# First expert's rows gathered with the 0/1 matrix as stationary operand, its second pass moved ahead of five tiles' transposes, and second rows staged for every expert

**Profiler page.** How to read it: one execution, slowest core, us unless ns; L and a number is a source line. 1 busy time by engine, 2 the same in 40 slices (tenths; PEclk the granted TensorE clock), 3 DMA queues, 4 the chain that set the end, 5 groups by cost and what they waited for, 6 DMA issues and landing times. The chain is left out here.

```text
span 587.5 us, 8130 instructions
## 1 busy us (share of the span) xinstructions
PE 496.4 (84%) x2958; PEld 250.5 (43%) x2959; DVE 226.3 (39%) x542; ACT 146.5 (25%) x281; POOL 111.0 (19%) x185
## 2 busy tenths in 40 slices
PE   1769979999879999987979998897887898797864
PEld 1225569664579544667433332233232223232221
DVE  2689964999941203743521100011010010000086
ACT  3546862720238300330110100101000000001042
POOL 2000511988920124105000000000000000000341
PEclk9998989999979999975879999999889879999988
DMA  8990140738499960206999985679999999999832
GB/s 296 344 393 12 34 164 2 280 136 321 149 374 328 373 252 0 108 2 249 423 415 417 395 322 208 257 287 386 425 419 423 424 421 422 423 421 419 275 133 108
DMA packets 38147, 165.10 MB, mean 281 GB/s; under 512 B 2760, under 2 KB 3528, under 8 KB 32352
## 3 DMA queue, kind: packets, MB, share of 16 engines
q1 hardware_dynamic: 31408, 146.32, 63.1%
q10 hardware_dynamic: 4288, 10.33, 4.6%
q0 software_dynamic: 2416, 7.98, 3.8%
HBM read 153.28 MB, written 11.34 MB: 280 GB/s over the span
## 5 line engine op out<-in xcount | busy, mean ns | idle before, releaser
L706 PE MATMUL psum<-arena 128*64 128x512 f32 x672 | 160.4, 633 | 18.6 <-DVE arena L1510 11.2
L706 PEld LDWEIGHTS psum<-arena 128*64 128x64 f32 x672 | 52.4, 145 | 115.2 <-issue 109.0
L719 PE MATMUL psum<-arena 128*64 128x512 f32 x336 | 80.9, 625 | 18.2 <-ACTq L1038 14.5
L1515 DVE TENSOR_TENSOR arena<-arena,psum 128x256 f32<-128x256 f32 x21 | 8.8, 421 | 186.9 <-ACT arena L1011 186.9
L1765 POOL DMA_INDIRECT arena<-sorted_outputs,src_u x6 | 5.7, 953 | 278.9 <-DMA sorted_outputs<-arena 277.3
L719 PEld LDWEIGHTS psum<-arena 128*64 128x64 f32 x336 | 26.4, 144 | 66.2 <-issue 66.2
L1011 ACT ACTIVATE arena<-psum 128x256 f32<-128x256 f32 x21 | 8.0, 383 | 149.5 <-PE psum L706 149.5
L635 PE MATMUL psum<-arena 128*128 128x512 f32 x96 | 41.5, 592 | 0.0
L635 PEld LDWEIGHTS psum<-arena 128*128 128x128 f32 x96 | 18.2, 190 | 22.3 <-issue 22.0
L505 PE MATMUL psum<-arena 128*128 128x388 f32 x64 | 24.0, 524 | 0.8 <-ACT arena L874 0.8
L463 PE MATMUL psum<-arena 128*2 128x512 f32 x64 | 15.9, 644 | 9.7 <-DMA arena<-in_w_mod 9.7
(11 more groups left out here) (315 smaller groups left out, 651.3 us busy)
## 6 DMA issues: line engine op xcount, KB each, us to landing
arena<-in_w_gate SPq DMA_DIRECT2D x16, 2048.0 KB, 15.1
arena<-in_w_up SPq DMA_DIRECT2D x16, 2048.0 KB, 19.9
arena<-in_w_down SPq DMA_DIRECT2D x16, 2048.0 KB, 17.9
arena<-in_w_mod SPq DMA_DIRECT2D x12, 2048.0 KB, 15.1
arena<-in_w_in SPq DMA_DIRECT2D x3, 2048.0 KB, 18.8
sorted_outputs<-arena ACTq DMA_DIRECT2D x38, 128.0 KB, 7.6
arena<-in_w_out SPq DMA_DIRECT2D x2, 2048.0 KB, 14.4
arena<-modulation_rows ACTq DMA_DIRECT2D x3, 1024.0 KB, 10.3
```

The costliest lines, as they stand in the source:

```text
L706: last = mm(bank[0][HALF * t:HALF * t + HALF, :], xs[:, k, :], gu[:, :, k, t * 256:t * 256 + 256], start=(k == 0), stop=(k == KD - 1))
L719: last = mm(bank[4][HALF * h:HALF * h + HALF, :], hiddenT[:, s * P + t * HALF:s * P + t * HALF + HALF], dn[:, 2 * t + s, h * 512:h * 512 + ...
```

**Starting point.**

| | us |
|---|---|
| median of 3 runs | 586.64 (584.04 to 589.21) |
| the profiled execution | 589.38, span 587.5 |
| TensorE busy | 496.4 (84%) |
| VectorE busy | 226.3 (39%) |
| ScalarE busy | 146.5 (25%) |
| DMA | 165.10 MB, mean 281 GB/s |

**Reference program.**

```python
def _moe(h, router_w, router_b, w_gate, w_up, w_down):
    scores = jax.nn.sigmoid((h @ router_w).astype(jnp.float32))
    ...
    expert = g[:, None] * EXPERTS_PER_GROUP + loc        # two experts of each token
    w = jnp.take_along_axis(scores, expert, axis=1)
    w = w / jnp.sum(w, axis=-1, keepdims=True)
    gates = jnp.sum(jax.nn.one_hot(expert, N_EXPERTS, dtype=jnp.float32) * w[..., None], axis=1)
    hg = jnp.einsum('td,edf->tef', h, w_gate)            # 1024 x 512 per expert
    hu = jnp.einsum('td,edf->tef', h, w_up)
    act = jax.nn.silu(hg) * hu * gates[..., None].astype(h.dtype)
    return jnp.einsum('tef,efd->td', act, w_down)        # 512 x 1024 per expert
```

**Modification.**

- The gather of the first 64 rows is turned round. Before, `h2` was the stationary operand (128 columns) and `places` the moving one (64 columns), in 24 matmuls that gave the rows already transposed. After, `places` is stationary and `h2` moves, in 12 matmuls of 256 columns; ScalarE and VectorE copy the result to `first_rows`, TensorE transposes it in four steps, and both copy it to `xs`.
- Of the six tiles of sorted rows only the first is transposed ahead of the first expert's second pass, and it is put before the transposes of `onehots`; the other five come after that pass. The first turn of each expert loop is unrolled for this, and the pairs of PSUM banks for the tiles change.
- `xs` has two sides. The second 64 rows of every expert are staged into side 1 ahead of the branch, whether the expert has that many or not.
- SyncE issues the second expert's weight loads before it waits for the scatter and reads the sorted rows back; the third expert's gate weights no longer wait for the tiles' transposes, its up and down weights still do.
- Some semaphores are merged into others (not shown), and `hTs` is shorter.

```diff
@@ -46,9 +46,11 @@
 PAIRS = 2 * NT * P
 HALF = 64
 SORTED = PAIRS + 2 * P
+READ = PAIRS + P + HALF
 SETS = 3
 PASSES = 6
 OUT_BANK = (4, 5, 6, 7, 0, 1)
+SORT_BANK = ((4, 5), (6, 7), (3, 5), (6, 7), (3, 5), (6, 7))
 UNIT = 4096
 EPS = 1e-6
 PI = 3.141592653589793
@@ -159,8 +161,9 @@
         h2 = view(slot(6), NT, D)
         h2T = view(F + 3072, KD, NT * P)
         hsr = view(slot(7), 6, D)
-        hTs = view(F + 3072, KD, SORTED)
-        xs = view(F + 11264, KD, HALF)
+        hTs = view(F + 3072, KD, READ)
+        xs = view(F + 10752, 2, KD, HALF)
+        first_rows = view(F + 12544, 512)
         hiddenT = view(F + 11776, 256)
         sg = view(F + 12032, 256)
         hidden = view(F + 12288, 256)
@@ -386,18 +389,20 @@
             sp.wait_ge(S("fin_done"), 1)
             load_gate_up(0, 0)
             load_down(0, 0)
-            for t in range(6):
-                if t == 0:
-                    sp.wait_ge(S("tok_sent"), 16 * 6)
-                sp.dma_start(hsr[:, t, :], hsd[t * P:(t + 1) * P, :]).then_inc(S(f"hs_in{t}"), 16)
             sp.wait_ge(S("unit_used"), 15)
             load_gate_up(1, 1)
             sp.wait_ge(S("yt_done"), 4)
             sp.wait_ge(S("modd_in5"), 16)
             load_down(1, 1)
+            sp.wait_ge(S("tok_sent"), 16 * 6)
+            for t in range(6):
+                sp.dma_start(hsr[:, t, :], hsd[t * P:(t + 1) * P, :]).then_inc(S(f"hs_in{t}"), 16)
+            sp.wait_ge(S("first_ready"), 1)
+            sp.wait_ge(S("onehots_done"), 1)
+            sp.wait_ge(S("pad_sent"), 48)
+            sp.dma_start(expert_weights(2)[0][:, 0], wg[:, 2, :, :]).then_inc(S("gu_in2"), 16)
             sp.wait_ge(S("hs_ready"), 12)
-            sp.wait_ge(S("pad_sent"), 48)
-            load_gate_up(2, 2)
+            sp.dma_start(expert_weights(2)[0][:, 1], wu[:, 2, :, :]).then_inc(S("gu_in2"), 16)
             load_down(2, 2)
             for e in range(SETS, NE):
                 reload(e % SETS, e)
...
@@ -688,14 +692,14 @@
                         pe.wait_ge(S("hs_copied_a") if h == 0 else S("hs_copied_v"), t - 1)
                     for kk in range(4):
                         k = 4 * h + kk
-                        last = tr(bank[4 + 2 * (t % 2) + h][:, kk * P:(kk + 1) * P],
+                        last = tr(bank[SORT_BANK[t][h]][:, kk * P:(kk + 1) * P],
                                   hsr[:, t, :].rearrange("p (q k) -> p k q", k=KD)[:, k, :], ident[:, :])
                     last.then_inc(S("hs_ready"), 1)
 
             pe.wait_ge(S("exp_done"), 1)
             pe.wait_ge(S("mrow_done"), 8)
 
-            def gate_up(j, at, fresh):
+            def gate_up(j, at, fresh, side=0):
 
                 gu = expert_weights(j)[0]
                 pe.wait_ge(S("x_staged"), at + 1)
@@ -703,7 +707,7 @@
                     pe.wait_ge(S(f"gu_in{j}"), fresh * 32)
                 for k in range(KD):
                     for t in range(2):
-                        last = mm(bank[0][HALF * t:HALF * t + HALF, :], xs[:, k, :],
+                        last = mm(bank[0][HALF * t:HALF * t + HALF, :], xs[:, side, k, :],
                                   gu[:, :, k, t * 256:t * 256 + 256], start=(k == 0), stop=(k == KD - 1))
                 last.then_inc(S("gated"), 1)
 
@@ -738,13 +742,22 @@
                 pe.sem_inc(S("crossed"), PASSES - done)
                 pe.sem_inc(S("downed"), PASSES - done)
 
-            def expert_rest(j, e, use):
+            def other_sorted_columns():
+                pe.wait_ge(S("late_copied"), 2)
+                for t in range(1, 6):
+                    sorted_columns(t)
+                pe.wait_ge(S("hs_copied_a"), 6)
+                pe.wait_ge(S("hs_copied_v"), 6)
+
+            def expert_rest(j, e, use, is_first=False):
 
                 n = pe.value_load(n_i[0:1, bass.ds(e, 1)], min_val=0, max_val=NT * P)
                 with pe.If(n > HALF):
-                    gate_up(j, turn(1, e), None)
+                    gate_up(j, turn(1, e), None, 1)
                     down(j, use + 1, turn(1, e), turn(0, e))
                     transposes(turn(1, e))
+                    if is_first:
+                        other_sorted_columns()
                     with pe.If(n > P):
                         gate_up(j, turn(2, e), None)
                         down(j, use + 1, turn(2, e), turn(1, e))
@@ -759,39 +772,49 @@
                     with pe.Else():
                         skipped(e, 2)
                 with pe.Else():
+                    if is_first:
+                        other_sorted_columns()
                     skipped(e, 1)
 
             pe.sem_inc(S("downed"), 1)
             pe.wait_ge(S("placed"), 1)
-            for k in range(KD):
-                for t in range(NT):
-                    last = mm(bank[2][:, k * HALF:k * HALF + HALF],
-                              h2[:, t, :].rearrange("p (q k) -> p k q", k=KD)[:, k, :], places[:, t, :],
-                              start=(t == 0), stop=(t == NT - 1))
+            for t in range(NT):
+                for b in range(2):
+                    for h in range(2):
+                        k = 4 * h + 2 * b
+                        last = mm(bank[2 + 3 * b][HALF * h:HALF * h + HALF, 0:256], places[:, t, :],
+                                  h2[:, t, :].rearrange("p (q k) -> p k q", k=KD)[:, k:k + 2, :],
+                                  start=(t == 0), stop=(t == NT - 1))
+            last.then_inc(S("first_ready"), 1)
+            pe.wait_ge(S("first_held"), 2)
+            for kk in range(4):
+                last = tr(bank[1 - kk // 2][:, kk % 2 * P:kk % 2 * P + P], first_rows[:, kk * P:kk * P + P], ident[:, :])
             last.then_inc(S("first_sorted"), 1)
+            pe.wait_ge(S("first_staged"), 1)
             gate_up(0, 0, 1)
+            sorted_columns(0)
             pe.wait_ge(S("onehots_done"), 1)
             for i in range(2 * NT):
                 last = tr(bank[1 + 2 * (i // 4)][:, (i % 4) * P:(i % 4) * P + P], onehots[:, i // NT, i % NT, :],
                           ident[:, :])
             last.then_inc(S("late_ready"), 1)
-            sorted_columns(0)
             transposes(0)
-            for t in range(1, 6):
-                sorted_columns(t)
             pe.wait_ge(S("int_done"), 1)
-            pe.wait_ge(S("hs_copied_a"), 6)
-            pe.wait_ge(S("hs_copied_v"), 6)
-            with pe.Fori(0, 5) as i:
+
+            def three_experts(i):
                 for j in range(SETS):
                     e = i * SETS + j
-                    expert_rest(j, e, i)
+                    expert_rest(j, e, i, is_first=(isinstance(e, int) and e == 0))
                     if j == 2:
                         down(j, i + 1, turn(PASSES, e), turn(PASSES - 1, e))
                     gate_up((j + 1) % SETS, turn(0, e + 1), i + (j + 1) // SETS + 1)
                     if j < 2:
                         down(j, i + 1, turn(PASSES, e), turn(PASSES - 1, e))
                     transposes(turn(0, e + 1))
+
+            three_experts(0)
+            with pe.Fori(1, 5) as i:
+                three_experts(i)
             expert_rest(0, LAST, 5)
             down(0, 6, turn(PASSES, LAST), turn(PASSES - 1, LAST))
             pe.wait_ge(S("late_copied"), 2)
...
@@ -999,22 +1022,29 @@
             row_half(7)
             A(warm[:, 0:1], epsc[:, :], ACT.Silu)
 
+            act.wait_ge(S("first_ready"), 1)
+            A(first_rows[:, 0:256], bank[2][:, 0:256], ACT.Copy).then_inc(S("first_held"), 1)
+            act.wait_ge(S("first_sorted"), 1)
+            A(xs[:, 0].rearrange("p (h k) j -> p h k j", h=2)[:, :, 0:2, :],
+              bank[1][:, 0:256].rearrange("p (k h j) -> p h k j", k=2, h=2), ACT.Copy).then_inc(S("first_staged"), 1)
+
+            def gate(at):
+
+                act.wait_ge(S("gated"), at + 1)
+                A(sg[:, :], bank[0][:, 0:256], ACT.Silu).then_inc(S("silued"), 1)
+
+            def sorted_copy(t):
+                act.wait_ge(S("hs_ready"), 2 * t + 1)
+                A(hTs[:, 0:4, t * P:(t + 1) * P], bank[SORT_BANK[t][0]][:, :].rearrange("p (a b) -> p a b", a=4),
+                  ACT.Copy).then_inc(S("hs_copied_a"), 1)
+
+            gate(0)
+            sorted_copy(0)
             act.wait_ge(S("late_ready"), 1)
             for i in range(2):
                 n = 4 - 2 * i
                 A(late_T.rearrange("p a t c -> p (a t c)")[:, 512 * i:512 * i + n * P], bank[1 + 2 * i][:, 0:n * P],
                   ACT.Copy).then_inc(S("late_copied"), 1)
-
-            def gate(at):
-
-                act.wait_ge(S("gated"), at + 1)
-                A(sg[:, :], bank[0][:, 0:256], ACT.Silu).then_inc(S("silued"), 1)
-
-            gate(0)
-            for t in range(6):
-                act.wait_ge(S("hs_ready"), 2 * t + 1)
-                A(hTs[:, 0:4, t * P:(t + 1) * P], bank[4 + 2 * (t % 2)][:, :].rearrange("p (a b) -> p a b", a=4),
-                  ACT.Copy).then_inc(S("hs_copied_a"), 1)
 
             act.wait_ge(S("int_done"), 1)
```

(101 more changed lines are left out.)

**Outcome.** The kernel now needs 2.6% more time.

| | before | changed | ratio |
|---|---|---|---|
| median of 10 runs each, us | 586.22 (579.5 to 590.12) | 599.12 (594.76 to 602.7) | 1.0259, 95% interval 1.0209 to 1.0309 |
| profiled execution, us | 589.38, span 587.5 | 602.67, span 600.9 | |

A forecast was written before the change was run, and what follows sets the result against it. TensorE's own work was to set the pace where the change acts, beside the weight stream from 386 us on. A gain of about 5.5 us, plus 1.45, less 1, gave about 6 us: 580.5 us, range 575.5 to 586.5.

The forecast's parts named there:

- no transfer ends a wait where the change acts: Where the change acts, TensorE was said to be paced by its own work, its clock and short chains through VectorE.
- took 1 us off: Allowance of 1 us for the second expert's 6.3 MB moving during the scatter and the sorted rows coming later.
- this way of ending on the other side: Read-back over 10 us late, TensorE idle for its first tile, two gate passes at low clock: 593 us; slower 0.07.
- The turned gather: Gathering the first 64 rows: 24 records of 256 columns at the low clock, 5.3 us instead of 11.69.
- copies and transposes: After the gather, before the first pass: two rounds of copies and four transposes, estimated to add 2.7 us.
- From second pass to second expert: Gate 7.1, down and transposes 3.8, five tiles 4.6, copying and branching 3.3: 18.8 us before the second expert.
- Two terms of the clock: First pass kept at 9.89 us; second expert's gate pass put at 9.8 rather than 7.09 us, giving back 2.7.
- The staged second rows: Staging the second rows ahead of the branch was to remove the 1.45 us wait at 374.12.
- a gain of about 8: Start of the second expert: about 306 us instead of 314.21, before 2.7 us is given back by its slower gate pass.
- what is gained early moves the end by as much: Gains before 386 us were to move the whole weight stream, and the end, by about as much.

**Why the prediction was wrong.**

The prediction was 580.5 us, about 6 us faster; the kernel took 599.1 instead of 586.2, about 13 us slower.

**Main cause: the second expert's weights, issued ahead of the read-back of the sorted rows.** The forecast held that no transfer ends a wait where the change acts, and took 1 us off for these 6.3 MB moving while tokens are scattered. This is the step that failed: a transfer did end a wait, of 10.1 us, and the early weights cost about 12 us. The scatter (3.1 MB, GpSimd's queue) and the weights share the same DMA engines, whose share in those 15 us rose from 0.54 to 1.00. The read-back of the sorted rows waits for the whole scatter: it was issued 15.9 us after the last scatter instead of 4.5, and TensorE, whose first pass had become shorter, stood 10.1 us idle for the first tile of these rows. With the read-back put first again and all else of the change left, the kernel took 586.6 us (ratio 1.003). With the old order of the tiles and no unrolled code, it took 596.6 us with the early weights and 584.6 without. So in both orders the early weights cost about 12 us. The early weights were not needed either: with the read-back first, they were issued at 276.1 us, and the second expert's pass began at 299.3 with no wait for weights.

The Trainium skill, "DMA: Bandwidth & Descriptors", section "Queues, rings and completion order", says that each DMA engine goes round between the queues that have work, packet by packet. The trace agrees: from 272 to 278 us of the changed kernel the scatter's queue got 319 packets through and the weights' queue 314, where the scatter alone got 597 through in 6 us of the kernel before (268 to 274). So the scatter was still served, at about half its pace, and ended 11.4 us later:

```profile
q1 hardware_dynamic: 314, 1.28, 55.0%
q0 software_dynamic: 319, 1.12, 45.8%
```

```profile
q0 software_dynamic: 597, 2.18, 92.6%
```

The columns are packets, MB and the share of the 16 engines' time; q0 carries the scatter, q1 the weights. The first two lines are of the changed kernel, the third is of the kernel before.

The forecast named this way of ending on the other side (a read-back over 10 us late, TensorE idle for its first tile, 593 us), but gave slower only 0.07. The traffic was worked out as 15 us at 417 GB/s; set against 11 us of scatter in the trace before, on the same engines, it could not leave the scatter's end within 1 us.

**The sizes ahead of it held in the main.** The turned gather was forecast at 5.3 us and took 5.77; copies and transposes at 2.7 and took 1.7 (270.72 less 263.21 and 5.77). From second pass to second expert I forecast 18.8 us, and it was 19.4 (310.93 less 291.52). Two terms of the clock were too high: the first pass ran in 7.09 us, where I had kept 9.89 (the granted clock from 262 to 277 us was 0.79 of 2.4 GHz, where it was 0.58 before), and the second expert's gate pass, forecast at 9.8 us, took 7.3 us. The staged second rows cut the wait before the fourth expert's second pass from 1.45 to 0.67 us, where I had counted all of the 1.45. With the read-back first, the second expert's pass started 11.5 us earlier after the gather's start than in the kernel before, where the forecast had a gain of about 8. Part of the 11.5 is the slow second pass (9.82 us) of that one execution; against an execution of the same computation with its code shifted, where that pass took 7.09 us, the gain is 8.7.

**A second step failed too: that what is gained early moves the end by as much.** Of those 8.7 to 11.5 us nothing was left at the end: 586.6 us against 586.1 of the kernel before measured beside it. The traces show where the changed kernel loses time on the way.

- Behind the second expert, TensorE waits 4.5 us for its own sequencer, at a branch that skips further passes; in the trace the branch instruction lasts 5.9 us there, and no branch of TensorE lasts over 0.5 us in the kernel before. The next gate pass then takes 8.5 us (8.5 to 9.9 in the four kernels with this wait) instead of 7.09. This is a wait for code: with the read-back, the order and the loops put back the wait was still there, and with the same computation and only the code behind 12 us shifted by 40 instructions it fell from 5.24 to 0.67 us and the kernel from 584.6 to 580.3 us. These two medians come from separate sets of runs, at ratios of 0.9975 (0.9933 to 1.0017) and 0.9833 (0.9716 to 0.995) to the kernel before, whose intervals just overlap; the wait itself is the firmer evidence. The traces fit: in the four with the wait, a packet of TensorE's code begins to cross 2.5 to 3.9 us after this branch begins; in three others it has crossed 0.8 to 1.0 us before, and the branch takes under 0.6 us; in the last it arrives as the branch begins, which takes 1.4 us. The shortened gather had moved that code by some 40 instructions.
- At the entry of the loop, behind the turn that is written out, there is another such wait of 4.7 us. Unrolling alone, put into the kernel before, gave it too (5.2 us) and cost 0.75% (0.27 to 1.23).
- From the seventh expert to the last the changed kernel lost 3.2 us against the one before. No run isolates them, but about 2.7 us are two products of the same shapes that took longer, a gate product 9.86 instead of 8.78 and a down product 5.35 instead of 3.65 us, at a granted clock of 0.91 over that stretch instead of 0.93.
- From the last expert to the end it lost 3.8 us. Of these, 2.0 are one add of VectorE on the way to the last down product: it took 3.24 us beside an add of GpSimd that had begun first, and 1.23 where VectorE's began first. Of the rest, 0.9 is a later start of the joins (VectorE's adding up of the two expert outputs of a token, of which this add is one) and 0.9 the last down product itself (5.95 instead of 5.08 us). The kernel before, then the changed one:

```profile
566.87 1.23 DVE L1604 TENSOR_TENSOR arena<-arena 128x1024 f32<-128x1024 f32 x1
567.07 3.22 POOL L1771 TENSOR_TENSOR arena<-arena 128x1024 f32<-128x1024 f32 x1 [7.60 <-ACT arena L1080]
```

```profile
576.73 2.78 POOL L1826 TENSOR_TENSOR arena<-arena 128x1024 f32<-128x1024 f32 x1 [8.35 <-ACT arena L1121]
577.34 3.24 DVE L1662 TENSOR_TENSOR arena<-arena 128x1024 f32<-128x1024 f32 x1
```

This add is a matter of timing and not part of the change: it took 1.23 us with the read-back, the order and the loops put back, and 3.25 us with the same computation and the code shifted. In all eight traces it is short where VectorE began first and long where GpSimd did.

Where these waits are out of the way, an early gain does carry far. With only the turned gather, the staged second rows and the split of the third expert's loads left, and the code shifted, the kernel was 6.7 us ahead at the second expert and still 6.8 us at the seventh, against the kernel before with its code shifted. From there to the last expert, one wait of 2.6 us for weights took part of it, and at the end the add above took 2.0 more; 2.7 us were left in these executions. The medians were 580.3 and 586.3 us.

The Trainium skill, "Runtime: NRT & Kernel Launch", section "Instruction fetch mechanics", says that a taken branch to code that is not at hand holds the engine until the piece is fetched. The trace agrees: from 321 to 327 us of the changed kernel, where the first such wait lies, one packet of code crosses the DMA engines beside a full weight stream:

```profile
q1 hardware_dynamic: 175, 2.53, 100.5%
q8 instruction: 1, 0.02, 1.1%
```

Columns as above; q8 carries the packet of code. The packet itself takes 1.1 us of the 5.9 that the branch lasts.

So the balance of the changed kernel against the one before, counted from the gather's start in the profiled executions, is: 0.1 us lost up to the second expert (the gain eaten by the wait for the read-back), 4.4 to the third (the wait for code), 3.0 to the fourth (the gate product behind that wait 1.4 us longer, a down product 1.7), 0.8 gained to the sixth, 3.0 lost to the seventh (2.0 of them the wait at the entry of the loop), 3.2 to the last, 3.8 to the end: 16.8 us, rounded. The gather began 3.4 us earlier in that execution, which leaves the 13.4 us between the spans. That it began earlier is not the change's doing: in the kernel before, with only its later code shifted, the gather began at 262.3 us.

**What to carry to other kernels.**

A load that is issued early is not free because the queues look half empty: ask which transfer already on the way ends a wait, and what the new one does to its end; a scatter that has to be complete before the next step should be clear of bulk loads. With weights in turns, issue the small transfer that the engine needs next ahead of the large one that it needs later. When code is written out or shortened ahead of a loop with branches, look in the next trace for waits on an engine's own sequencer; they can cost as much as the change gives, and they need not come from the part that was changed. Before a gain or a loss of a few microseconds in one trace is read as the change's, compare a second execution of the same computation.

**What the runs showed of the hardware.**

A wait for code beside a full weight stream cost several microseconds on TensorE: its branch instructions lasted 4.9 to 6.4 us in the five kernels that show it, of which 3.7 to 5.2 us were idle time of the matmuls, though the packet of code took about 1 us. Of the three kernels without such a wait, two have their code shifted, by 35 and 40 instructions.

A scatter of 3.1 MB ended 4.5 us after its last issue with the DMA engines half busy, and 15.9 us after it beside 6.3 MB of weights; while both were under way, the two queues got as many packets through as each other (319 and 314 in 6 us).

An add of VectorE over 128 x 1024 elements in float32 took 1.23 us in the four kernels where it began before an add of GpSimd of the same size, and 3.24 to 3.27 us in the four where it began after it.
